# Two row products ended sum by sum, logit masks in float32r, gate logits with held weight columns

**Profiler page.** How to read it: one execution, slowest core, us unless ns; L and a number is a source line. 1 busy time by engine, 2 the same in 40 slices (tenths; PEclk the granted TensorE clock), 3 DMA queues, 4 the chain that set the end, 5 groups by cost and what they waited for, 6 DMA issues and landing times.

```text
span 2050.8 us, 34530 instructions
## 1 busy us (share of the span) xinstructions
PE 1938.4 (95%) x14256; PEld 1814.3 (88%) x14256; DVE 1467.6 (72%) x2235; ACT 983.8 (48%) x1563; POOL 235.3 (11%) x182
## 2 busy tenths in 40 slices
PE   6899999999999998999799989998999899999998
PEld 6898999898989997999798879997999798888997
DVE  5655699866477987887677676997676767676555
ACT  5434544563454445555534454435555534455443
POOL 0210111112001110111000001110111000001111
PEclk9999999999999999999899999999999999999999
DMA  5223699432249863655342338983555333253452
GB/s 231 84 102 124 252 341 342 153 115 92 83 166 358 333 253 120 240 242 220 134 144 104 146 127 346 356 335 134 193 184 185 126 142 105 102 185 141 173 188 96
DMA packets 53293, 384.27 MB, mean 187 GB/s; under 512 B 5904, under 2 KB 6032, under 8 KB 6928
## 3 DMA queue, kind: packets, MB, share of 16 engines
q1 hardware_dynamic: 53136, 382.05, 49.6%
HBM read 380.98 MB, written 1.05 MB: 186 GB/s over the span
## 4 chain that ended last, share of the span: by engine, by line
PE 80%; DVE 11%; ACT 4%; issue 3%; DMA 1%; DVEq 0%; SPq 0%; ACTq 0%
PE stream L466 16%; PE stream L467 16%; PE stream L468 16%; PE works L480 5%; PE works L481 5%; PE works L482 5%; DVE w_lo L1156 2%; ACT w_hi L879 2%; DVE mx L1265 2%; PE stream L522 1%; PE stream L523 1%; PE stream L524 1%; PE works L801 1%; DMA raw<-w 1%; DVE x L1245 1%
## 5 line engine op out<-in xcount | busy, mean ns | idle before, releaser
L1156 DVE TENSOR_TENSOR w_lo<-raw,w_hi 128x1024 fp32r<-128x1024 f32 x572 | 737.7, 1307 | 177.8 <-ACT w_hi L879 151.5
L466 PE MATMUL stream<-h_hi,w_hi 128*128 128x256 f32 x2976 | 855.6, 288 | 5.3 <-DVE w_lo L1156 5.1
L467 PE MATMUL stream<-h_lo,w_hi 128*128 128x256 f32 x2976 | 848.2, 285 | 0.0
L468 PE MATMUL stream<-h_hi,w_lo 128*128 128x256 f32 x2976 | 847.6, 285 | 0.0
L879 ACT ACTIVATE w_hi<-raw 128x1024 fp32r<-128x1024 f32 x572 | 591.2, 1051 | 110.9 <-PE works L482 76.5
L466 PEld LDWEIGHTS stream<-h_hi,w_hi 128*128 128x128 f32 x2976 | 577.5, 194 | 12.8 <-issue 9.6
L467 PEld LDWEIGHTS stream<-h_lo,w_hi 128*128 128x128 f32 x2976 | 577.6, 194 | 2.0
L468 PEld LDWEIGHTS stream<-h_hi,w_lo 128*128 128x128 f32 x2976 | 577.1, 194 | 0.0
L1637 POOL TENSOR_TENSOR g_lo<-hid,g_hi 128x256 fp32r<-128x256 f32 x140 | 190.9, 1365 | 1595.5 <-ACT g_hi L909 1595.5
L1059 ACT ACTIVATE gate_t<-stream 128x256 f32<-128x256 f32 x132 | 50.7, 384 | 423.4 <-PE stream L468 420.9
L480 PE MATMUL works<-w_hi,g_hi 128*128 128x512 f32 x528 | 207.1, 392 | 1.2 <-DVE w_lo L1156 1.2
(11 more groups left out here) (407 smaller groups left out, 2162.5 us busy)
## 6 DMA issues: line engine op xcount, KB each, us to landing
raw<-w SPq DMA_DIRECT2D x294, 1024.0 KB, 4.8
mx<-w SPq DMA_DIRECT2D x64, 1024.0 KB, 7.0
par<-p_in SPq DMA_DIRECT2D x2, 1110.0 KB, 7.2
x<-x_in SPq DMA_DIRECT2D x1, 1024.0 KB, 6.9
mx<-bt_in SPq DMA_DIRECT2D x2, 512.0 KB, 5.9
out<-x SPq DMA_DIRECT2D x4, 256.0 KB, 2.4
con<-const_in SPq DMA_DIRECT2D x1, 968.0 KB, 4.8
par<-p_in SPq DMA_DIRECT2D x1, 225.0 KB, 7.0
```

Of the source, the lines that this page charges most:

```text
L466: mm(o, hi, r_hi[:, kt, :], start=first, stop=False, skip_group_check=True)
L467: mm(o, hi, r_lo[:, kt, :], start=False, stop=False, skip_group_check=True)
L468: last = mm(o, lo, r_hi[:, kt, :], start=False, stop=end, skip_group_check=True)
L1156: v.tensor_tensor(w_lo[:, q % SLOTS, :], raw[:, chunk_of_unit[q] % RAWS, (q % 2) * UNIT:(q % 2 + 1) * UNIT], w_hi[:, q % SLOTS, :].bitcast ...
```

**Old kernel.**

| what | value |
|---|---|
| time, median of 3 | 2046.43 us (2041.68 to 2052.47) |
| the profiled execution's own time | 2052.59 us |
| its span | 2050.8 us |
| mean granted TensorE clock | 0.967 of full speed |
| TensorE matmul busy | 1938.4 us (95%) |
| VectorE busy | 1467.6 us (72%) |
| ScalarE busy | 983.8 us (48%) |
| GpSimd busy | 235.3 us (11%) |
| TensorE's share of the chain that ended last | 80% (VectorE 11%, ScalarE 4%, issue 3%) |
| TensorE idle before the first transposes of a transition | 57.2 us in 8 waits |

**Reference program.**

```python
def hybrid_layer(x, ...):          # first block, twice; then rms_norm(x, final_norm_g)
    ...                            # h = rms_norm(x) @ w_in: q, k, v, gate logits (8 columns), ...
    x = x + mixed @ w_out
    ...
    x = x + (jax.nn.silu(h2 @ ffn_w_gate) * (h2 @ ffn_w_up)) @ ffn_w_down
    return x

def forgetting_attention(q, k, v, f_logit):    # second block's mixer, 8 heads of width 64
    log_f = jax.nn.log_sigmoid(f_logit.astype(f32))
    cum = jnp.cumsum(log_f, axis=1).transpose(0, 2, 1)
    ...
        s = jnp.einsum('bhqd,bhkd->bhqk', q_blk, kt).astype(f32) * scale
        s = s + (cq_blk[..., None] - cum[:, :, None, :])
        s = jnp.where(k_pos[None, :] <= q_pos[:, None], s, -jnp.inf)
        p = jax.nn.softmax(s, axis=-1).astype(vt.dtype)
    ...

def second_block(x, c, ...):
    ...
        x = post_add(x, swiglu(pre(x, 0), ffn_w_in[l, 0], ffn_w_out[l, 0]), 0, FFN_RES)
        y = token_mixer(pre(x, 1), ...)
        x = post_add(x, y, 1, 1.0)
        x = post_add(x, swiglu(pre(x, 2), ffn_w_in[l, 1], ffn_w_out[l, 1]), 2, FFN_RES)
    ...
```

**Change tried.** The last two units of each row product are worked sum by sum: sum 0 takes both units, then sum 1, and so on. To allow that, the last gate pair of an FFN (`gu` 21) moves ahead of `down` 9, and `out` 6 takes two units. The decay rows are held as a float32r pair (`cum_hi`, `cum_lo`), and identity and mask as float32r, so `score` has three float32r matmuls in place of two float32 ones. `gates` and `flog` hold 8 weight columns and stream 256 tokens of `hf`, in four groups of 32 output rows; ScalarE copies the four partial sums, and a later step (`gsum`, `fsum`) adds them and turns them. Of a norm's eight `hf` tiles, ScalarE now makes the even ones and VectorE the odd ones, once all transposes are done; the transposes' places in PSUM are dealt out anew. Two copies of the attention output (`hout`) move in the list.

```diff
         if 2 * j + 3 < FT:
-            out.append(("gu", 2 * j + 3))
+            out.insert(len(out) - (2 * j + 4 == FT), ("gu", 2 * j + 3))
...
     [("norm", 0), ("pair", 0), ("crow", 0), ("lead", 1), ("silu", 0), ("pair", 1), ("gates", 0), ("lead", 6),
-     ("silu", 1), ("pair", 6), ("lead", 2), ("decay", 0), ("pair", 2), ("nsum", 0), ("lead", 3), ("silu", 2),
+     ("silu", 1), ("gsum", 0), ("pair", 6), ("lead", 2), ("decay", 0), ("pair", 2), ("nsum", 0), ("lead", 3), ("silu", 2),
      ("pair", 3), ("lead", 8), ("silu", 3), ("pair", 8), ("lead", 9), ("nsum", 1), ("pair", 9), ("nroot", 1),
...
-    + [("out", k) for k in range(3, DT)] + [("acc", 1), ("norm", 1)]
+    + [("out", k) for k in range(3, DT - 1)] + [("acc", 1), ("norm", 1)]
     + ffn_order()[:8] + [("grow", 0)] + ffn_order()[8:] + [("acc", 0)]
...
-    ("pair", 0), ("flog", 0), ("bu", 0), ("pair", 1), ("fwd", 0), ("pair", 2), ("bu", 1), ("rec", 0),
+    ("pair", 0), ("flog", 0), ("bu", 0), ("pair", 1), ("fsum", 0), ("fwd", 0), ("pair", 2), ("bu", 1), ("rec", 0),
...
-    ("pair", 15), ("norm_p", 6), ("score", 7), ("hout", 1), ("attend", 4), ("turnp", 5),
-    ("glu", 0), ("norm_p", 7), ("attend", 5), ("turnp", 6),
-    ("glu", 1), ("hout", 2), ("attend", 6), ("turnp", 7), ("hsplit", 0),
+    ("hout", 1), ("pair", 15), ("norm_p", 6), ("score", 7), ("attend", 4), ("turnp", 5),
+    ("glu", 0), ("norm_p", 7), ("attend", 5), ("turnp", 6), ("hout", 2),
+    ("glu", 1), ("attend", 6), ("turnp", 7), ("hsplit", 0),
     ("glu", 2), ("attend", 7), ("hsplit", 1), ("glu", 3), ("hout", 3), ("glu", 4), ("hsplit", 2),
     ("glu", 5), ("hsplit", 3), ("glu", 6), ("glu", 7)]
...
+
+            def product_rows_end(unit, kts, r_hi, r_lo, sums):
+
+                pe.wait_ge(s_lo_ready, unit + 2)
+                for q in range(2 * TT):
+                    for e, kt in enumerate(kts):
+                        slot = (unit + e) % SLOTS
+                        hi = w_hi[:, slot, (q % 2) * 512:(q % 2) * 512 + 512]
+                        lo = w_lo[:, slot, (q % 2) * 512:(q % 2) * 512 + 512]
+                        a_hi = r_hi[:, kt, (q // 2) * P:(q // 2 + 1) * P]
+                        a_lo = r_lo[:, kt, (q // 2) * P:(q // 2 + 1) * P]
+                        mm(sums[q][:], a_hi, hi, start=False, stop=False)
+                        mm(sums[q][:], a_lo, hi, start=False, stop=False)
+                        last = mm(sums[q][:], a_hi, lo, start=False, stop=e == 1)
+                        if q == 2 * TT - 1:
+                            last.then_inc(s_unit_done, 1)
+                        elif e:
+                            last.then_inc(s_bank_done, 1)
...
+                elif kind == "down" and i == FT // 2 - 1:
+                    pe.wait_ge(s_glo_done, n["g"])
+                    product_rows_end(n["split"], [(FT - 2) % 4, (FT - 1) % 4], g_hi, g_lo, after_down)
                 elif kind == "down":
                     for e in range(2):
                         row = 2 * i + e
-                        base = n["g"] - min(2 * i + 3, FT)
+                        base = n["g"] - (2 * i + 3 if i < FT // 2 - 2 else FT)
                         pe.wait_ge(s_glo_done, base + row + 1)
                         product_rows(n["split"] + e, row % 4, g_hi, g_lo, after_down, row == 0, row == FT - 1)
...
+                    elif i < DT - 2:
+                        pe.wait_ge(s_hlo_done, n["h"] - DT + i + 1)
+                        product_rows(n["split"], i - 4, h_hi, h_lo, after_out, False, False)
                     else:
-                        pe.wait_ge(s_hlo_done, n["h"] - DT + i + 1)
-                        product_rows(n["split"], i - 4, h_hi, h_lo, after_out, False, i == DT - 1)
+                        pe.wait_ge(s_hlo_done, n["h"])
+                        product_rows_end(n["split"], [2, 3], h_hi, h_lo, after_out)
...
+                elif kind == "mout" and i == DT // 2 - 1:
+                    pe.wait_ge(s_hlo_done, n["h"])
+                    product_rows_end(n["split"], [2, 3], h_hi, h_lo, after_down)
...
                     for q in range(2 * TT):
                         pe.wait_ge(s_xs_done, 4 * n["turn"] + q + 1)
                         for j in range(4):
-                            kt = 4 * (q % 2) + j
-                            a = (kt % 2) * T + (q // 2) * P
-                            last = tr(into[kt // 2][:, a:a + P], xs[:, q // 2, kt * P:(kt + 1) * P], ident)
-                        last.then_inc(s_pe_turn, 1)
-                elif kind == "gates":
-                    pe.wait_ge(s_hf_done, n["h"])
+                            kt, t = 4 * (q % 2) + j, q // 2
+                            last = tr(turned_tile(into, kt)[:, t * P:(t + 1) * P], xs[:, t, kt * P:(kt + 1) * P], ident)
+                        if q % 2:
+                            last.then_inc(s_pe_turn, 1)
+                elif kind in ("gates", "flog"):
+                    pe.wait_ge(s_hhi_done, n["h"])
+                    dst = work[0] if kind == "gates" else turned
+                    for kt in range(DT):
+                        by = p1_(L, "w_ba", kt * 8, kt * 8 + 8) if kind == "gates" else p2_(L, "w_f", kt * 8, kt * 8 + 8)
+                        last = mm(dst[32 * (kt % 4):32 * (kt % 4) + 8, 0:T], by, hf[:, kt, :], start=kt < 4,
+                                  stop=kt >= 4, skip_group_check=True)
+                    last.then_inc(s_pe_part, 1)
+                elif kind in ("gsum", "fsum"):
+                    pe.wait_ge(s_part_sb, 4 * (2 * (B - 1) + L + 1))
+                    dst = work[0] if kind == "gsum" else turned
                     for c in range(TT):
-                        for kt in range(DT):
-                            last = mm(work[0][:, c * 8:c * 8 + 8], hf[:, kt, c * P:(c + 1) * P],
-                                      p1_(L, "w_ba", kt * 8, kt * 8 + 8), start=(kt == 0), stop=(kt == DT - 1))
-                    last.then_inc(s_pe_ba, 1)
+                        last = mm(dst[:, c * 8:c * 8 + 8], part[:, c * P:(c + 1) * P], c_("sel"), start=True, stop=True)
+                    last.then_inc(s_pe_ba if kind == "gsum" else s_pe_f, 1)
...
                     rows = slice(64 * e, 64 * e + 64)
                     evacuated(pe, 2, L, "pair", 5)
                     pe.wait_ge(s_cm_done, 2 * (L + 1))
+                    pe.wait_ge(s_cl_done, 2 * (L + 1))
+                    pe.wait_ge(s_masks_done, 2)
                     if AH * L + i > 0:
                         pe.wait_ge(s_p_exp, 2 * (AH * L + i))
                     o = work[2]
-                    mm(o[:, 0:384], ident[:, i:i + 1].to_broadcast([P, P]), cumrows, start=True, stop=False,
-                       skip_group_check=True)
-                    mm(o[:, P:384], ident, c_("pen", P), start=False, stop=False, skip_group_check=True)
+                    pick = ident_r[:, i:i + 1].to_broadcast([P, P])
+                    mm(o[:, 0:384], pick, cum_hi, start=True, stop=False, skip_group_check=True)
+                    mm(o[:, 0:384], pick, cum_lo, start=False, stop=False, skip_group_check=True)
+                    mm(o[:, P:384].rearrange("p (a n) -> p a n", a=2), ident_r[:], pen_r[:].unsqueeze(1).to_broadcast([P, 2, P]),
+                       start=False, stop=False, skip_group_check=True)
                     mm(o[:, 0:T], q2[rows, hp, P:T], k2[rows, hp, :], start=False, stop=False, skip_group_check=True)
                     mm(o[:, T:384], q2[rows, hp, 0:P], k2[rows, hp, 0:P], start=False, stop=True,
                        skip_group_check=True).then_inc(s_pe_sc, 1)
...
-                        for t in range(DT):
-                            round_h(n, t)
+                        into = turned_into(B, kind, i)
+                        gain = p1_(L, f"norm{i + 1}") if B == 1 else s2["A"][:, 8 * i:8 * i + 8]
+                        for made, split in ((0, None), (None, 0), (2, None), (None, 1), (None, 2), (4, None), (None, 3),
+                                            (None, 4), (6, None), (None, 5), (None, 6), (None, 7)):
+                            if made is not None:
+                                t = made
+                                act.wait_ge(s_pe_turn, 2 * n["turn"] + 2)
+                                if B == 1:
+                                    f(hf[:, t, :], turned_tile(into, t), ACT.Copy, scale=gain[:, t:t + 1])\
+                                        .then_inc(s_hfa_done, 1)
+                                else:
+                                    f(hf[:, t, :], turned_tile(into, t), ACT.Identity, scale=gain[:, t:t + 1],
+                                      bias=modv[:, L, i, 0, t:t + 1]).then_inc(s_hfa_done, 1)
+                            elif split % 2:
+                                round_h(n, split)
+                            else:
+                                act.wait_ge(s_hfa_done, 4 * n["turn"] + split // 2 + 1)
+                                f(h_hi[:, split, :], hf[:, split, :], ACT.Copy).then_inc(s_hhi_done, 1)
...
```

(75 more changed lines are left out.)

**After the run.** Run time went down by 1.6%.

| kernel | median | runs | ratio to the kernel before beside it, 95% interval |
|---|---|---|---|
| before | 2046.02 us | 2041.68 to 2052.47 | |
| changed | 2012.90 us | 2011.14 to 2016.08 | 0.9837 (0.9808 to 0.9866) |
| changed, in a later series | 2013.79 us | 2009.14 to 2015.89 | 0.9804 (0.9789 to 0.9819) |

The change takes 33 us, 1.6%.

What follows compares the result with a forecast made beforehand. TensorE was taken to bound the kernel nearly everywhere, a serial ScalarE and VectorE chain at the ten transitions. Savings of 12 + 14 + 12 - 4 = 34 us gave 2012 us, between 1997 and 2031.

Steps and rivals of the forecast that it cites:

- Masks: Scores of 16 heads: the new three matmuls should take 0.48 us, against 1.4 us each before; 12 us saved with some overlap.
- Gate logits: At four places: 2 us saved at each, 1.5 us more for part of the slow clock; 14 us in all.
- The step that failed: First block's two gate logits: 3.5 us of gain counted for each, matmul time and part of the slow clock.
- Transitions: Ten transitions: 9 us saved over six behind an FFN, squares and adds starting sooner; 3 us over the other four.
- making the normed tiles `hf` on two engines: In the transitions: gains little because it now waits for all transposes; 4 us charged as a loss.

**Why the prediction came out at the right time, and not for all of its reasons.**

The kernel went from 2046.0 to 2012.9 us (2012 was forecast). The main cause: TensorE lost less time in the two token mixers of the second block, which became 17.0 and 20.0 us shorter, together 37 of the 37.7 us by which the traced spans differ. Of these 37 us the traces show 9.6 us in the masks of the 16 heads, 5.7 us in the matmuls of the gate logits, 7.2 us of waits for the attention output's copies that are gone, and 4.4 us less waiting behind the FFN ahead of each mixer. The remaining 10 us fit the clock, an estimate by subtraction: in the two mixers it stood at its lower level for 47.8 us before and for 13.7 us now.

Put back singly, three parts lengthen the mixers again: the order of the output copies by 13.3 us, the gate logits of the mixer by 13.7 us, the masks by 9.4 us. On the whole time they cost 8.5, 8.1 and 7.9 us, and the traced stages read high. With 9.3 us for the row products, and with two parts that cost time (7.1 us for the first block's gate logits, 5.1 us for making the normed tiles on two engines), the single parts add up to 21.6 us, where the change as a whole took 33.1 and 38.8 us in its two series. To which parts the rest belongs is not shown; stretches of low clock that several parts share are one way to it.

Point by point:

- *Masks, 12 us forecast.* The forecast priced the decay row and the mask of each head as three float32r matmuls in place of two float32 ones. The mechanism was right, the size a little high: 9.4 us in the mixers and 7.9 us of the whole time with the float32 masks put back. The old price, 1.4 us a head, came from busy times, in which tails overlap; from start to start it was 1.16 us, against 0.56 us now.
- *Gate logits, 14 us at four places: 2 us of matmul time and 1.5 us of slow clock at each.* Right in the mixer and too small, wrong in the first block. In the mixer 32 short matmul instructions of 4.19 us became 16 of 0.98 us and 0.36 us of late sums. From within the short ones on, TensorE had run at the lower of two clock levels for 10 us; with them put back the mixers lost 6.2 and 7.5 us in the traces, of which 3.5 each were forecast. The Trainium skill, "TensorE: Matmul & The Clock Gate", section "What's actually happening", says of the clock that "the default state is throttled, and activity releases the throttle". Here the granted clock was 0.50 from 1010.39 to 1020.63 us: it fell during 32 matmul instructions that stream 8 columns each, with no wait of TensorE since 1000.5 us.
- *The step that failed:* counting 3.5 us of gain for each of the two gate logits in the first block. With the old form put back there, the kernel got faster, 2006.65 us, so the new form costs 7.1 us. It needs ScalarE to copy four partial sums. In the trace these copies waited 3.19 us for a memset that stood behind six convolution operations on VectorE, and took 1.57 us. Everything behind on ScalarE came later: TensorE waited 4.3 us in two layers for these copies, ahead of the late sums, and its wait for ScalarE's squares ahead of the first norm sums went from 6.0 to 10.8 us. Nor did the traces of the two forms differ in slow clock behind the second layer's gate logits: 3.4 us with either. That the copies and their wait are the cause is read from the traces; no run moved the memset alone.
- *A term that was missing:* the attention output's copies, two of which moved ahead in the order of work. In the kernel before TensorE waited 7.2 us in four waits for them, and behind the first wait of each mixer the clock was low for 3.4 us. With the old order put back the wait is 8.4 us, the low stretch is there again, and the time is 8.5 us longer. The prediction didn't price that part at all.
- *Transitions, 12 us forecast (9 behind the FFNs, 3 behind the other row products), less 4 us for making the normed tiles `hf` on two engines.* Both signs right, and the sizes near. With the row products run unit by unit and the last gate pair at its old place, the time is 9.3 us longer and TensorE's wait ahead of the transposes 57.0 us, not 46.3. From the kernel before to the changed one these waits lost 8.7 us behind five FFNs, 1.9 us behind the two mixers, and nothing behind the first block's output products. With `hf` made by VectorE alone the time is 5.1 us shorter.

That the sum held is luck: the missing 8 to 13 us for the copies and the 1 to 7 us by which the mixer's gate logits were under-counted made up for the first block's gate logits, forecast as 7 us of gain and measured as 7 us of loss.

**What to carry to other kernels.**

Price a matmul from start to start, not from its busy time, and look at the clock behind a run of very short matmuls: what follows may pay more than the run itself. When a part is moved from the engine that bounds to one with time to spare, follow that engine's list to the next thing the first one waits for; average load says nothing about what stands ahead of the new work. In a change of many parts price each of them, also two lines moved in a list.

**What the runs showed of the hardware.**

- Float32 matmuls with 8 weight columns each and 256 streamed columns, dealt out to four groups of 32 output rows, take 0.98 us for 16 instructions, 61 ns each; a float32 matmul instruction of 256 columns over the whole array took 0.26 us from start to start (1074.21 to 1074.73 us for two).
- TensorE had no wait in the 32 short float32 matmul instructions of the mixer's old gate logits (8 streamed columns each), and still the granted clock fell during them to 0.50, for 10 us: the work behind took 2.06 and 2.08 us, not 1.16 and 1.18, and 256-column matmuls 0.21 us, not 0.12. This is so in both mixers of the kernel before and of the one with that part put back, and in no trace with the new form.
- Behind the first wait for the attention output's copies in each mixer (1.72 us in the kernel before) the granted clock was 0.50 for 3.4 us, in the kernel before and with the old order of the copies put back, and in no trace with the copies moved.
- The length of one stage moves by 2 to 3 us between traces of the same kernel (205.67 and 207.53 us for the first, 202.89 and 200.80 us for the FFN behind the first mixer, 187.38 and 190.40 us for the first block's second gated layer), while others repeat to 0.02 us (202.24 and 202.26 us for the second mixer).
